# Gate and up products of the experts: weights stationary instead of tokens

**Profiler page.** One profiled execution on the slowest core, in us unless ns is written; L12 is line 12 of the kernel. 1 busy time (PEld: TensorE's weight loads), 2 busy tenths in 40 slices (PEclk: granted clock), 3 DMA queues, 4 the chain that ended last, 5 costly groups with the idle time before them and its releaser, 6 DMA issues.

```text
span 1548.5 us, 21692 instructions
## 1 busy us (share of the span) xinstructions
PE 1517.9 (98%) x7982; PEld 1275.6 (82%) x7982; DVE 1162.0 (75%) x1031; ACT 947.2 (61%) x874; POOL 40.1 (3%) x53
## 2 busy tenths in 40 slices
PE   7999999999999999999999999999999999999997
PEld 6679999999968888788788878878878887887886
DVE  6436666566633788987888888888888889888886
ACT  5434433334434676776776777677677677667775
POOL 2300000000400000000000000000000000000000
PEclk9759999999958999999999999999999999999999
DMA  9103544544401698898998989889899898989992
GB/s 367 71 28 139 188 176 179 185 170 164 164 1 55 248 360 337 334 352 335 344 332 343 359 325 368 336 329 361 325 348 334 341 356 332 361 328 337 352 367 96
DMA packets 58509, 419.16 MB, mean 271 GB/s; under 512 B 7008, under 2 KB 7008, under 8 KB 7776
## 3 DMA queue, kind: packets, MB, share of 16 engines
q1 hardware_dynamic: 58464, 418.53, 71.8%
HBM read 417.46 MB, written 1.05 MB: 270 GB/s over the span
## 4 chain that ended last, share of the span: by engine, by line
PE 92%; DVE 3%; ACT 3%; issue 2%; DMA 0%; DVEq 0%; ACTq 0%; SPq 0%
PE bank L425 27%; PE bank L427 26%; PE bank L426 26%; PE bank L520 3%; PE bank L688 2%; PE bank L494 2%; PE bank L740 2%; ACT w_hi L792 1%; DVE w_lo L1044 1%; PE bank L506 1%; DVE xg_lo L1328 1%; PE bank L541 0%; DMA raw<-w_mix 0%; PE bank L699 0%; PE bank L698 0%
## 5 line engine op out<-in xcount | busy, mean ns | idle before, releaser
L1044 DVE TENSOR_TENSOR w_lo<-raw,w_hi 128x2048 fp32r<-128x2048 f32 x396 | 903.0, 2292 | 252.9 <-ACT w_hi L792 251.6
L792 ACT ACTIVATE w_hi<-raw 128x2048 fp32r<-128x2048 f32 x396 | 755.2, 1914 | 209.9 <-PE bank L427 208.7
L425 PE MATMUL bank<-w_hi,xg_hi 128*128 128x512 f32 x896 | 359.8, 402 | 4.5 <-DVE w_lo L1044 4.1
L427 PE MATMUL bank<-w_hi,xg_lo 128*128 128x512 f32 x896 | 354.3, 395 | 0.0
L426 PE MATMUL bank<-w_lo,xg_hi 128*128 128x512 f32 x896 | 354.3, 395 | 0.0
L425 PEld LDWEIGHTS bank<-w_hi,xg_hi 128*128 128x128 f32 x896 | 168.5, 188 | 45.7 <-issue 7.2
L427 PEld LDWEIGHTS bank<-w_hi,xg_lo 128*128 128x128 f32 x896 | 168.3, 188 | 40.6
L426 PEld LDWEIGHTS bank<-w_lo,xg_hi 128*128 128x128 f32 x896 | 168.5, 188 | 37.8
L425 PE MATMUL bank<-w_hi,ht_hi 128*128 128x512 f32 x448 | 178.6, 399 | 2.4 <-DVE w_lo L1044 2.4
L425 PE MATMUL bank<-xn_hi,w_hi 128*128 128x272 f32 x608 | 176.4, 290 | 0.5 <-DVE xn_lo L1050 0.5
L427 PE MATMUL bank<-w_hi,ht_lo 128*128 128x512 f32 x448 | 176.8, 395 | 0.0
(11 more groups left out here) (187 smaller groups left out, 1363.3 us busy)
## 6 DMA issues: line engine op xcount, KB each, us to landing
raw<-w_moe SPq DMA_DIRECT2D x336, 1024.0 KB, 6.9
raw<-w_ffn SPq DMA_DIRECT2D x42, 1024.0 KB, 4.8
raw<-w_mix SPq DMA_DIRECT2D x18, 1024.0 KB, 6.0
h_t<-x_t SPq DMA_DIRECT2D x2, 544.0 KB, 4.3
out<-n_tok SPq DMA_DIRECT2D x2, 512.0 KB, 2.7
pw<-pool_w SPq DMA_DIRECT2D x1, 512.0 KB, 12.5
g_final<-final_g SPq DMA_DIRECT2D x1, 512.0 KB, 12.9
router<-w_router SPq DMA_DIRECT2D x1, 32.0 KB, 12.1
```

The lines of the kernel that those rows point to most:

```text
L425: pe.matmul(o, a_hi, b_hi, start=start, stop=False)
L427: return pe.matmul(o, a_lo, b_hi, start=False, stop=stop)
L792: act.activation(w_hi[:, g % SPLIT, :], raw[:, g % RAW, :], ACT.Copy).then_inc(hi_ready, 1)
L1044: dve.tensor_tensor(w_lo[:, g % SPLIT, :], raw[:, g % RAW, :], w_hi[:, g % SPLIT, :].bitcast(F32), ALU.subtract).then_inc(lo_ready, 1)
```

**Timings so far.**

| | before |
|---|---|
| time, median of 2 runs | 1550.07 us (1546.37 to 1553.78) |
| the profiled execution, its span | 1548.5 us |
| PE busy | 1517.9 us (98%), 7982 matmuls |
| PEld (weight loads) busy | 1275.6 us (82%) |
| DVE busy | 1162.0 us (75%) |
| ACT busy | 947.2 us (61%) |
| the chain that ended last | PE 92%, DVE 3%, ACT 3%, issue 2% |
| HBM read | 417.46 MB, 270 GB/s over the span |

**Reference program.**

```python
def moe_swiglu(x, w_router, w_gate, w_up, w_down):        # x: 272 tokens x 1024
    logits = (x @ w_router).astype(jnp.float32)
    top_vals, top_idx = lax.top_k(logits, TOP_K)          # 2 of 8
    ...
    for e in range(N_EXPERTS):
        y = y + gate_full[:, e:e + 1] * swiglu(x, w_gate[e], w_up[e], w_down[e])
    return y
# swiglu: (silu(x @ w_gate) * (x @ w_up)) @ w_down; D = 1024, D_FF = 3584, all float32
# x of the experts is rmsnorm(h, g) = h * rsqrt(mean(h * h) + EPS) * g
```

**Modification.** The gate and up products take 128x128 blocks of the weights as the stationary operand and let the 128 gathered tokens move. The result has the feature on the partition, so the transposes of the hidden activations are gone. The norm factor is multiplied into the tokens before they are gathered (in `keep_input`), so that `slot_rstd` and its two small matmuls are gone. The groups of gate and up weights are laid out anew in memory: all 1024 rows of 256 features, instead of 512 rows of 512 features; their sizes and order stay. The diff, cut to its core:

```diff
             def gather(r):
...
-                for t in range(NT):
-                    m = pe.matmul(bank[:, 7, SEQ + 2:SEQ + 3], pick[:, t, :],
-                                  rstd2[:, t:t + 1], start=t == 0, stop=t == NT - 1)
...
                 def hidden_half(g, b):
-                    whi, wlo = weights(MOE + g, "p (k m) -> p k m", i, k=4)
-                    half = g % 2
-                    if g in (0, 1):
-                        pe.wait_ge(xg_lo_ready, 2 * i + g + 1)
-                    for k in range(4):
-                        kk = 4 * half + k
-                        m = split_product(bank[:, b, :], xg_hi[:, kk, :], xg_lo[:, kk, :],
-                                          whi[:, k], wlo[:, k], kk == 0, kk == KT - 1)
+                    whi, wlo = weights(MOE + g, "p (k m) -> p k m", i, k=KT)
+                    for f in range(2):
+                        ff = 2 * (g % 2) + f
+                        for k in range(KT):
+                            if g == 0 and f == 0 and k % 4 == 0:
+                                pe.wait_ge(xg_lo_ready, 2 * i + k // 4 + 1)
+                            cols = slice(f * P, (f + 1) * P)
+                            m = split_product(bank[:, b, ff * P:(ff + 1) * P], whi[:, k, cols], wlo[:, k, cols],
+                                              xg_hi[:, k, :], xg_lo[:, k, :], k == 0, k == KT - 1)
                     m.then_inc(weights_done, 1)
...
-                        if n == STEPS - 2 and a == 0:
-                            turn_hidden(STEPS - 1)
-
-                def turn_hidden(n):
-                    pe.wait_ge(e_h_ready, 1 + STEPS * i + n + 1)
-                    for f in range(4):
-                        m = pe.transpose(bank[:, 2, f * P:(f + 1) * P], e_h[:, f * P:(f + 1) * P], ident[:])
-                    m.then_inc(ht_psum, 1)
...
             def keep_input(n, t):
...
-                act.activation(x_tok[:, t, cols], h_tok[:, t, cols], ACT.Copy).then_inc(x_tok_ready, 1)
+                act.activation(x_tok[:, t, cols], h_tok[:, t, cols], ACT.Copy,
+                               scale=rstd2[:, t:t + 1]).then_inc(x_tok_ready, 1)
...
-                            act.activation(e_silu[:], bank[:, 0, :], ACT.Silu,
-                                           scale=slot_rstd[:]).then_inc(e_silu_ready, 1)
+                            act.activation(e_silu[:], bank[:, 0, :], ACT.Silu).then_inc(e_silu_ready, 1)
                         if j == e_turned(n):
-                            act.wait_ge(ht_psum, 1 + STEPS * i + n + 1)
-                            act.activation(ht_hi[:, n % 2], bank[:, 2, :].rearrange("p (f m) -> p f m", f=4),
+                            act.wait_ge(e_h_ready, 1 + STEPS * i + n + 1)
+                            act.activation(ht_hi[:, n % 2], e_h[:].rearrange("p (f m) -> p f m", f=4),
                                            ACT.Copy).then_inc(ht_hi_ready, 1)
...
-                            dve.scalar_tensor_tensor(e_h[:], bank[:, 1, :], slot_rstd[:], e_silu[:],
-                                                     ALU.mult, ALU.mult).then_inc(e_h_ready, 1)
+                            dve.tensor_tensor(e_h[:], bank[:, 1, :], e_silu[:], ALU.mult).then_inc(e_h_ready, 1)
...
-    gate, up = (w[0].reshape(EXPERTS, 2, 4, P, STEPS, 512).transpose(0, 4, 1, 3, 2, 5).reshape(
+    gate, up = (w[0].reshape(EXPERTS, KT, P, STEPS, 2, 2 * P).transpose(0, 3, 4, 2, 1, 5).reshape(
         EXPERTS, STEPS, 2, P, GW) for w in (moe_w_gate, moe_w_up))
```

More of the change, by code:

```diff
@@ L146, in build @@
             slot_gate = r("slot_gate", [P, 1])
-            slot_rstd = r("slot_rstd", [P, 1])
             e_silu = r("e_silu", [P, 512])
@@ L235, in build @@
         slots_ready = sem("slots_ready")
-        slot_rstd_ready = sem("slot_rstd_ready")
         gathered_psum = sem("gathered_psum")
@@ L242, in build @@
         e_h_ready = sem("e_h_ready")
-        ht_psum = sem("ht_psum")
         ht_hi_ready = sem("ht_hi_ready")
@@ L706, in _ @@
             end = pe.value_load(rounds[0:1, 0:1], min_val=EXPERTS, max_val=2 * EXPERTS)
-            pe.nop().then_inc(ht_psum, 1)
             pe.nop().then_inc(scattered_psum, 4)
@@ L710, in hidden_half @@
                 def hidden_half(g, b):
-                    whi, wlo = weights(MOE + g, "p (k m) -> p k m", i, k=4)
-                    half = g % 2
-                    if g in (0, 1):
-                        pe.wait_ge(xg_lo_ready, 2 * i + g + 1)
-                    for k in range(4):
-                        kk = 4 * half + k
-                        m = split_product(bank[:, b, :], xg_hi[:, kk, :], xg_lo[:, kk, :],
-                                          whi[:, k], wlo[:, k], kk == 0, kk == KT - 1)
+                    whi, wlo = weights(MOE + g, "p (k m) -> p k m", i, k=KT)
[7 more added lines that the diff above has]
+                                              xg_hi[:, k, :], xg_lo[:, k, :], k == 0, k == KT - 1)
                     m.then_inc(weights_done, 1)
                 def expert_down(n):
-                    pe.wait_ge(ht_lo_ready, STEPS * i + n + 1)
+                    pe.wait_ge(ht_lo_ready, 1 + STEPS * i + n + 1)
                     for a in range(2):
@@ L753, in _ @@
                     if n == 1:
-                        turn_hidden(0)
                         pe.wait_ge(y_ready, 1 + 2 * i)
@@ L770, in _ @@
                         expert_down(n - 1)
-                        if n < STEPS - 1:
-                            turn_hidden(n)
                     if n == 3:
@@ L944, in _ @@
             for t in range(NT):
-                keep_input(0, t)
-            for t in range(NT):
                 act.wait_ge(h_tok_ready, NT + t + 1)
@@ L951, in _ @@
             token_rms(0)
-            for t in range(NT):
-                keep_input(1, t)
+            act.wait_ge(tok_rstd_ready, 1)
+            for n in range(2):
+                for t in range(NT):
+                    keep_input(n, t)
             split(MOE + 2)
@@ L961, in gathered_high @@
                                ACT.Copy).then_inc(xg_hi_ready, 1)
-            def slot_norms():
-                act.activation(slot_rstd[:], bank[:, 7, SEQ + 2:SEQ + 3], ACT.Copy).then_inc(slot_rstd_ready, 1)
             for b in range(2):
@@ L968, in _ @@
                 gathered_high(b)
-            slot_norms()
             act.wait_ge(route_step, ROUTED)
@@ L973, in _ @@
             act.nop().then_inc(e_silu_ready, 1)
+            act.nop().then_inc(ht_hi_ready, 1)
             act.nop().then_inc(y_ready, 1)
@@ L981, in step_of @@
                             act.wait_ge(e_h_ready, 1 + STEPS * i + n)
-                            if n == 0:
-                                act.wait_ge(slot_rstd_ready, i + 1)
-                            act.activation(e_silu[:], bank[:, 0, :], ACT.Silu,
-                                           scale=slot_rstd[:]).then_inc(e_silu_ready, 1)
+                            act.activation(e_silu[:], bank[:, 0, :], ACT.Silu).then_inc(e_silu_ready, 1)
                         if j == e_turned(n):
-                            act.wait_ge(ht_psum, 1 + STEPS * i + n + 1)
-                            act.activation(ht_hi[:, n % 2], bank[:, 2, :].rearrange("p (f m) -> p f m", f=4),
+                            act.wait_ge(e_h_ready, 1 + STEPS * i + n + 1)
+                            act.activation(ht_hi[:, n % 2], e_h[:].rearrange("p (f m) -> p f m", f=4),
                                            ACT.Copy).then_inc(ht_hi_ready, 1)
@@ L1000, in step_of @@
                             gathered_high(1)
-                            act.wait_ge(e_h_ready, 1 + STEPS * (i + 1))
-                            slot_norms()
                         with act.Else():
@@ L1355, in _ @@
             dve.nop().then_inc(e_h_ready, 1)
+            dve.nop().then_inc(ht_lo_ready, 1)
             dve.nop().then_inc(scatter_added, 5)
@@ L1378, in step_of @@
                             dve.wait_ge(e_silu_ready, 1 + STEPS * i + n + 1)
-                            dve.wait_ge(ht_psum, 1 + STEPS * i + n)
-                            dve.scalar_tensor_tensor(e_h[:], bank[:, 1, :], slot_rstd[:], e_silu[:],
-                                                     ALU.mult, ALU.mult).then_inc(e_h_ready, 1)
+                            dve.wait_ge(ht_hi_ready, 1 + STEPS * i + n)
+                            dve.wait_ge(ht_lo_ready, 1 + STEPS * i + n)
+                            dve.tensor_tensor(e_h[:], bank[:, 1, :], e_silu[:], ALU.mult).then_inc(e_h_ready, 1)
                         if j == e_turned(n):
-                            dve.wait_ge(ht_hi_ready, STEPS * i + n + 1)
-                            dve.tensor_tensor(ht_lo[:, n % 2], bank[:, 2, :].rearrange("p (f m) -> p f m", f=4),
+                            dve.wait_ge(ht_hi_ready, 1 + STEPS * i + n + 1)
+                            dve.tensor_tensor(ht_lo[:, n % 2], e_h[:].rearrange("p (f m) -> p f m", f=4),
```

**Forecast.** TensorE's matmul pace was taken to bound the loop: 71 us more an expert for gate and up products, less 3 to 4 us and up to 0.5 us of waits, net +66, times 8 +530: likeliest 2080 us, range 2030 to 2150.

**After the run.** Slower: a run takes 40.9% more time than it did.

The kernel after takes 2184.59 us (median of 2 runs, 2184.45 to 2184.72) against 1550.07 us: 1.409 times as long, 95% interval 1.405 to 1.412. That is +634 us; the forecast was +530, with a range that ended at 2150.

What follows compares the result with a forecast made beforehand.

Steps and rivals of the forecast that it cites:

- TensorE bounds the loop: Loop over the experts: TensorE is busy 1008 of 1015 us, so the pace of the matmuls decides the time.
- the columns moved stay the same while the loads grow fourfold: Gate and up products: 336 matmuls of 512 columns become 1344 of 128, each behind its own 128x128 weight load.
- 0.111 us a matmul: Gate and up products: 1344 short matmuls at this pace take 149 us an expert, 71 more than before.
- That the load sets it: Short matmuls: 8 columns cost as much as 128, so the weight load sets a floor near 0.11 us.
- About 3 to 4 us an expert saved by the transposes and the norm's matmuls: TensorE, each expert: removing 28 transposes at 0.11 us and the norm's matmuls saves 3 to 4 us.
- up to 0.5 us of waits: TensorE, each expert: small waits of up to 0.5 us are removed as well.
- ScalarE, VectorE and the weight traffic don't bind: Gate and up groups: splits take about 2 us of the 5.3 us a group now has; weight traffic only slows.
- Full clock throughout, and a turn of the loop that costs what it did: Loop over the experts: full granted clock was read off the old loop; the sum of +66 us an expert has no turn term.

**Why the forecast was too low by 105 us.**

The main cause of the outcome is the load of the stationary operand. Before, an expert's gate and up products were 336 matmuls of 512 moving columns, 0.233 us apart. After, they are 1344 of 128 columns, and each has to wait for a 128x128 load of its own, 0.112 us, where 128 columns alone take 0.06. That is 150 us for an expert instead of 79, nearly +570 us in eight. It was shown from three sides. The old kernel with its 512-column matmuls merely cut into four of 128 took 2228.6 us, so neither the layout nor who is stationary matters. The new kernel with 256 columns moved behind each load took 2176.9 us, no more than with 128. And the new kernel with half of each weight block loaded took 1585.3 us, at 0.06 us a matmul.

The Trainium skill has this in "TensorE: Matmul & The Clock Gate", section "LDWEIGHTS (loading the stationary operand)": a load costs its number of columns divided by 1.2, in ns, however many rows it has. By that rule 128 columns are 107 ns and 64 are 53 ns, both estimates. At full clock this case's traces agree: 112 ns where 128 columns were loaded behind one another, and 60 ns, the time of the 128 moving columns, where 64 were. At half clock they differ from it: 213 ns where 128 columns were loaded, twice the rule, and here the measurement decides.

Point by point:

- TensorE bounds the loop, and the columns moved stay the same while the loads grow fourfold: right. The chain of waits after is 96% PE.
- 0.111 us a matmul, taken from short matmuls elsewhere in the old trace: right, it measured 0.112. That the load sets it, and no smallest distance between any two matmuls, the old trace could not tell apart; the run with half of each block loaded, at 0.060 us, did.
- About 3 to 4 us an expert saved by the transposes and the norm's matmuls, and up to 0.5 us of waits: nearly right, 3.0 us. Together with 0.112 for 0.111 this is 68 us an expert where 66 had been forecast, about 13 us in all.
- ScalarE, VectorE and the weight traffic don't bind: right. VectorE fell to 54% busy.
- Full clock throughout, and a turn of the loop that costs what it did: this step failed. The forecast read "full granted clock" off the old loop and carried it over, and its sum has no term for the turns. They cost 12 to 13 us each, 7 times, about 86 us: the range was missed by them. (Of the 5 us that are left, 3 lie ahead of the loop, whose first gate product starts at 516.8 instead of 513.9 us; their cause wasn't looked for.)

What a turn costs has two parts, and both follow from four times as many matmuls in the loop body. First a stall. The old loop was fetched once: 31 packets of instructions, none after the first round. The new one is fetched in every round, 144 packets, and TensorE stood for 2.3 to 2.7 us shortly after the jump back. That the length of the body does this was shown with the old kernel padded by 672 empty instructions: it fetched 53 packets between 700 and 1500 us where it had fetched none, and stood for 3.5 to 4.0 us at each turn. The traces also tie each stall to one packet: in the kernel after and the six variants there are 49 stalls, each has exactly one packet of instructions starting in it or at most 0.43 us before it, and TensorE went on 2.2 to 3.1 us after that packet had started.

The Trainium skill, "Runtime: NRT & Kernel Launch", section "Instruction fetch mechanics", says that a taken branch to instructions outside the window held near the engine forces a fetch before work goes on. The trace of the new kernel agrees in kind: the stall stands four matmuls behind the jump back and nowhere else in the round. The old kernel differs: that section's window is two pages of 256 instructions, the old loop has some 1160 matmuls and loads a round (an estimate from the counts of the trace), so by the rule it would be fetched at each jump too, but it wasn't.

Second, the clock. In the stall or just behind it the clock falls to 1.2 GHz, and it stayed there for 20 to 24 us, in which a matmul takes 0.21 us. This is where the load bites twice. The clock did not come back while 128-column matmuls ran behind 128-column loads. It came back when the scatter's 512-column matmuls ran; with the scatter moved 48 matmuls forward the kernel took 2150.9 us, 34 us less, and the stretches were 10 to 14 us. With 256 columns behind every load, or with loads of half the size, they were 3 to 7 us, or absent. So of the 12 to 13 us about 10 are the clock (9.1 in the products and 1.2 in the scatter in the round taken apart), and the stall is the rest.

The stalls differ in length, 2.3 to 2.7 us in the kernel after and 3.5 to 5.8 in the old kernel with its matmuls cut into pieces of 128 or 256 columns or with empty instructions added, bodies as long or shorter. The packet goes with it: it starts within 0.3 us of the start of the stall in the first and 1.2 to 3.4 us into it in the others. What stays open is why it starts when it does, and why 128-column matmuls behind 128-column loads don't bring the clock back.

**What to carry to other kernels.**

Price a matmul as the larger of two things, the columns it moves and the columns it loads, each taken from rows of its own. With 128 loaded, moving fewer than about 250 columns saves nothing here (an estimate: 0.112 us at the 0.233 us of 512 columns). So let the operand move that offers long rows, here the weights, and keep the 128 tokens stationary, even if the result then has to be turned (28 transposes cost 2.6 us an expert here, the turn-free form 71 us). If a change multiplies the instructions of a loop body, count the fetched packets of the old kernel: if they stop after the first round, the new one may lose that, and then each turn costs a stall and what the clock does after it. Long-column matmuls that are there anyway are best placed soon behind such a stall: moved forward by 48 short ones they saved 34 us here. Directly behind the stall wasn't tried.

**What the runs showed of the hardware.**

- An unused half of the stationary block isn't paid for: 64 of 128 columns loaded brought float32r matmuls of 128 columns from 0.112 to 0.060 us.
- The load slows with the clock: 128-column matmuls behind 128-column loads come 0.112 us apart at full clock and 0.213 at half. At half clock 128 columns alone take less, 0.107 us behind 64-column loads.
- A loop body with 336 + 168 large matmuls was fetched once and stayed; one with 672 + 168, or the first with 672 empty instructions added, was fetched in every round.
- Where such a loop turned, TensorE went on 2.2 to 3.1 us after the start of one instruction packet, in all 49 stalls of seven traces; the stall is the longer, the later in it that packet starts.
- An empty TensorE instruction that adds to a semaphore isn't free between matmuls of 0.233 us: six behind every three of them cost about 0.15 us a time (15.5 us over 104 such places), and between none and 0.4 us at a single one.
